# Sparse attention's pairs in another order: narrow and wide query tiles alternate within a group

### Which function is being tuned?

```python
SEL_BLOCK, N_SEL_BLOCKS, WINDOW_2 = 64, 16, 512
n_sel = min(N_SEL_BLOCKS, S // SEL_BLOCK)          # 8: with 512 tokens every block is selected
...
p_sel = masked_softmax(jnp.einsum('bghtd,bgtkd->bghtk', qg, k_g), (pos <= t[:, None])[:, :, None])
o_sel = jnp.einsum('bghtk,bgtkd->btghd', p_sel.astype(v_g.dtype), v_g)
...
p_win = masked_softmax(jnp.einsum('bghtd,bkgd->bghtk', qg, k_w), wmask)
o_win = jnp.einsum('bghtk,bkgd->btghd', p_win.astype(v_w.dtype), v_w)
o = g_blk[..., 0:1] * o_cmp + g_blk[..., 1:2] * o_sel + g_blk[..., 2:3] * o_win
```

### Which lines change?

The list is made in another order. Within a group, the query tiles were 0, 0, 1, 1, 2, 2, 3, 3 (each entry is two pairs, one for each branch). Now they are 0, 3, 0, 3, 1, 2, 1, 2. Widths by pair were four of 1 key tile, four of 2, four of 3, four of 4; they are now 1 1 4 4 1 1 4 4 2 2 3 3 2 2 3 3. The pairs themselves, their instructions and all waits are as before.

```diff
-        npairs = [(g, t, hp, b) for g in range(NSA_G) for t in range(NT) for hp in range(2) for b in range(2)]
+        mixed = [(t, hp) for narrow, wide in ((0, 3), (1, 2)) for hp in range(2) for t in (narrow, wide)]
+        npairs = [(g, t, hp, b) for g in range(NSA_G) for t, hp in mixed for b in range(2)]
         n_np = len(npairs)
```

### What does the profiler show before the change?

How to read it: one execution, slowest core, us unless ns; L and a number is a source line. 1 busy time by engine, 2 the same in 40 slices (tenths; PEclk the granted TensorE clock), 3 DMA queues, 4 the chain that set the end, 5 groups by cost and what they waited for, 6 DMA issues and landing times.

```text
span 1743.2 us, 27720 instructions
## 1 busy us (share of the span) xinstructions
PE 1710.2 (98%) x10482; PEld 1519.5 (87%) x10482; DVE 970.9 (56%) x1638; ACT 825.8 (47%) x1667; POOL 966.6 (55%) x703
## 2 busy tenths in 40 slices
PE   8999999999999999999999999999999999999998
PEld 6988887888888998999888978888988889989996
DVE  4345665244438861686058469984333498428832
ACT  4224553332335552455256358874543466426642
POOL 4544332334544874677347459982842458648862
PEclk9999999999999999999999999999999999999999
DMA  6422122123341433233334340002531223323331
GB/s 226 119 76 61 49 73 58 49 62 105 106 169 51 119 116 115 74 98 124 118 100 140 97 109 2 13 27 73 172 107 61 83 64 113 118 73 112 107 121 49
DMA packets 222902, 161.57 MB, mean 93 GB/s; under 512 B 9769, under 2 KB 197425, under 8 KB 222770
## 3 DMA queue, kind: packets, MB, share of 16 engines
q1 hardware_dynamic: 221712, 158.73, 29.9%
q10 hardware_dynamic: 1058, 1.07, 0.2%
HBM read 155.57 MB, written 2.11 MB: 90 GB/s over the span
## 4 chain that ended last, share of the span: by engine, by line
PE 85%; DVE 8%; issue 3%; ACT 2%; POOL 1%; DMA 0%; DVEq 0%; SPq 0%; ACTq 0%
PE psum L365 26%; PE psum L367 26%; PE psum L366 26%; DVE nprobL L2872 2%; DVE stat L2865 1%; PE psum L1173 1%; PE psum L451 1%; PE psum L2786 1%; DVE ffn_quarters L2072 1%; DVE ffn_tl L2082 1%; PE psum L1184 1%; PE psum L1196 1%; PE psum L1250 1%; PE psum L1232 0%; DVE oT L2883 0%
## 5 line engine op out<-in xcount | busy, mean ns | idle before, releaser
L352 POOL TENSOR_TENSOR w_low<-ring,w_high 128x1024 fp32r<-128x1024 f32 (+2 forms) x223 | 488.6, 2202 | 536.1 <-ACT w_high L344 535.8
L365 PE MATMUL psum<-hT,w_high 128*128 128x256 f32 (+1 forms) x1120 | 380.8, 340 | 0.0
L367 PE MATMUL psum<-hT,w_low 128*128 128x256 f32 (+1 forms) x1120 | 375.3, 335 | 0.0
L366 PE MATMUL psum<-hL,w_high 128*128 128x256 f32 (+1 forms) x1120 | 375.2, 335 | 0.0
L344 ACT ACTIVATE w_high<-ring 128x1024 fp32r<-128x1024 f32 (+2 forms) x223 | 211.5, 954 | 299.2 <-PE psum L367 289.7
L367 PEld LDWEIGHTS psum<-hT,w_low 128*128 128x128 f32 x1120 | 212.6, 190 | 22.0
L365 PEld LDWEIGHTS psum<-hT,w_high 128*128 128x128 f32 x1120 | 212.9, 190 | 19.4 <-DVE hL L470 0.2
L366 PEld LDWEIGHTS psum<-hL,w_high 128*128 128x128 f32 x1120 | 212.9, 190 | 19.1
L1841 POOL TENSOR_TENSOR w_low<-ffn_sums,w_high 128x512 fp32r<-128x512 f32 x120 | 164.1, 1381 | 74.0 <-ACT w_high L1836 73.9
L1841 POOL TENSOR_TENSOR w_low<-ring,w_high 128x512 fp32r<-128x512 f32 x120 | 164.5, 1384 | 47.5 <-ACT w_high L1836 46.0
L365 PE MATMUL psum<-ffn_th,w_high 128*128 128x256 f32 x640 | 181.7, 284 | 5.7 <-POOL w_low L1841 2.8
(11 more groups left out here) (447 smaller groups left out, 3721.5 us busy)
## 6 DMA issues: line engine op xcount, KB each, us to landing
ring<-in_w_in SPq DMA_DIRECT2D x58, 512.0 KB, 3.5
ring<-in_ffn_w_up SPq DMA_DIRECT2D x44, 512.0 KB, 3.7
ring<-in_w_gate SPq DMA_DIRECT2D x22, 512.0 KB, 3.7
ring<-in_w_up SPq DMA_DIRECT2D x22, 512.0 KB, 4.7
ring<-in_w_down SPq DMA_DIRECT2D x20, 512.0 KB, 4.0
ring<-in_ffn_w_down SPq DMA_DIRECT2D x20, 512.0 KB, 3.9
ring<-in_nsa_w_in SPq DMA_DIRECT2D x18, 512.0 KB, 3.4
ring<-in_ca_wkv SPq DMA_DIRECT2D x16, 512.0 KB, 3.6
```

The costliest lines, as they stand in the source:

```text
L352: nc.gpsimd.tensor_tensor(tile_view(w_low, n, SPLIT), tile_view(ring, n, RING), tile_view(w_high, n, SPLIT), ALU.subtract).then_inc(w_lo, 1)
L365: nc.tensor.matmul(ps, lhsT=sh, rhs=mh, start=first, stop=False)
L366: nc.tensor.matmul(ps, lhsT=sh, rhs=ml_, start=False, stop=False)
L367: return nc.tensor.matmul(ps, lhsT=sl, rhs=mh, start=False, stop=last)
```

### How fast was the old version?

| | before |
|---|---|
| time, median of 3 runs | 1747.66 us (1745.26 to 1747.93) |
| profiled execution's own time | 1744.97 us |
| its span | 1743.2 us |
| PE busy | 1710.2 us (98%) |
| DVE busy | 970.9 us (56%) |
| ACT busy | 825.8 us (47%) |
| POOL busy | 966.6 us (55%) |
| the chain that ended last, by engine | PE 85%, DVE 8%, issue 3%, ACT 2%, POOL 1% |

### What was expected?

DVE and POOL, nearly tied, were taken to bound the pair stage. About 1.0 us less in each of four groups, 4 us, less about 0.5 us given back in the first, made 1747.7 - 3.5 = 1744.2 us; range 1737 to 1750.

### Did it help?

Run time stayed within half a per cent, up by 0.26%.

| | before | after |
|---|---|---|
| time, median of 21 runs each | 1745.38 us (1743.08 to 1748.02) | 1750.46 us (1746.91 to 1753.35) |
| ratio to before | | 1.0026, 95% interval 1.0020 to 1.0032 |
| profiled execution, its span | 1744.97 us, 1743.2 us | 1747.05 us, 1745.3 us |
| DVE busy, POOL busy over the span | 970.9 us, 966.6 us | 970.7 us, 965.8 us |
| mean granted clock of the profiled execution | 0.997 | 0.998 |

The change made the kernel slower by 0.26%, about 5 us at the median. The profiled execution, one of the shortest of its 21, is only 2.1 us longer than that of before, so two things are to be explained: the 2.1 us, and what the median has beyond them. The median of 3 runs that the prediction started from, 1747.66 us, was 2.3 us above the one of 21 runs.

The account below looks back on a forecast made before the run.

Parts of the forecast that it names:

- The wide low parts lost their waits: DVE's wide low parts after short peaks wait 0.51 and 0.66 us for ACT's high part; the new order gives it time.
- about 1.0 us less in each of four groups: Pair stage: DVE's idle time shrinks as drain waits of 1.2 us a group go, not all won; 4 us in all.
- about 0.5 us is given back: First group: wide pairs now come before the pipeline is full, costing about 0.5 us, an estimate.
- the sum: Whole kernel: 4 us won over four groups, about 0.5 us given back in the first, so 1747.7 - 3.5 = 1744.2 us.
- POOL, named as nearly as busy as DVE: Pair stage: POOL busy 32.58 us of a 35.0 us group, DVE 32.47; its 1.29 us chunks now fall beside wide pairs.
- The way to the other side: Double banks stall an engine 0.5 to 0.66 us per width change, seven a group for four; some 7 us, 1755; slower 0.20.

### Why was the prediction wrong?

The forecast was a gain of 3.5 us, to 1744 us with a range of 1737 to 1750; the median measured is 1750.46 us, 5.1 us above before (ratio 1.0026, interval 1.0020 to 1.0032). The forecast started from 1747.7 us, a median of 3 runs; over 21 runs the kernel before took 1745.4.

**The main cause.** ACT copies a pair's transposed probabilities as their high part, and DVE then subtracts that to get the low part. In the new order a wide pair's exponentials (1.45 us on ACT) stand ahead of a narrow pair's high part, and DVE, which needs that high part for the narrow low part, has only 0.91 us of narrow work to bridge it. It waits 0.83 us there and 0.68 us at the next such place, and a group takes 35.62 us where it took 35.0. The same narrow stretch leaves PE idle for 0.81 and 0.27 us, and in some executions TensorE's granted clock then falls from 2.4 to 1.2 GHz for some 3.5 us, which makes that group 37.16 us long, 1.5 us more. At the head of the stage, too, the clock went down a second time in four of the six traces whose third pair is wide, another 1.5 us (first group 35.38 us in place of 33.90).

The parts add up. Counted from the stage's first peak to the end, the trace before took 712.4 us. The first trace of the change, with neither of these two extra stretches, took 2.2 us more; the second, with one of each, 5.1 us more, which is what the median shows. The order in the last three groups alone made the kernel 2.2 us slower at the median (ratio 1.0018), that in the first alone 1.3 us (ratio 1.0003, not told from zero); what their sum lacks, 1.5 us, has the size of one fall's price. With six needless matmuls in PE's idle stretch of each of the last three groups the slowdown was 2.7 us in place of 5.0 on the same chip.

This last run tests that the clock falls because PE is idle there: none of its 11 executions took over 1751 us, where 13 of 28 of the change did. That the wait for the high part is what makes a group longer is read from the traces: no run moved the high part ahead of the exponentials, or added a bank.

**What held.** The wide low parts lost their waits of 0.51 and 0.66 us, as forecast; an order that keeps four-tile pairs at the end of a group kept them (0.51 and 0.67 us). That DVE is the bound is not shown by any run: in all four orders tried the group's length and the sum of DVE's waits moved together within 0.1 us, but DVE's work was the same in all, so that they had to.

**The step that failed first: "about 1.0 us less in each of four groups".** It summed the waits that would go, about 1.2 us, and looked for new ones only on the side of wide low parts behind narrow peaks. The mirror of that, a narrow low part behind wide exponentials, was not looked at. It is visible beforehand, from durations alone: a wide peak is followed on ACT by two exponentials of 0.7 us each and by their accumulator reads, and whatever narrow work DVE has behind that peak is shorter. Of DVE's waits in a group, 1.61 us went (0.51, 0.66 and 0.44) and 2.28 came: 0.83 and 0.68 for narrow high parts behind wide exponentials, 0.58 in the drain, where a high part of two tiles now stands behind exponentials of three, and 0.19. Measured, a group takes 0.64 us more, not 1.0 less.

**The second step: "about 0.5 us is given back" at the head.** It named the place rightly: the first wide scores come as the third pair, with nothing else in the pipeline, while PE is granted 1.2 GHz (the second pair's peak to the third's took 2.68 us, before 1.52). The size depends on the execution. With the new order in the first group alone, and the clock at 1.2 GHz in two stretches, the first two groups together took 68.72 us where they took 67.26, 1.5 us more. With one stretch the first group is 1.5 us shorter, so that next to nothing would be given back, an estimate from these two lengths. The 0.5 us lies between; what it left out is the clock.

**What was not in the sum at all: the clock.** The profile before shows a fall of the granted clock to 0.5 at the head of the stage and none inside it; its longest idle stretch of PE inside a steady group was 0.48 us. A forecast that moves work so that PE gets idle for longer must carry the price of a fall, 1.5 us here, times how often it comes. The Trainium skill, "TensorE: Matmul & The Clock Gate", section "A second HAM failure mode: psum-queue depth-cycling", describes this kind of loss: a kernel that cycles through its PSUM banks leaves PE short idles between groups of matmuls, and its clock goes down and up again. The traces here agree as to the kind: the fall comes behind two waits of PE for banks to come free, 0.81 and 0.27 us. It does not come each time: these two waits stand eleven times in four traces, and a fall behind three of them.

**POOL, named as nearly as busy as DVE, was no bound.** Start to start, POOL's instructions and their gaps fill about 34 of a group's 35.0 us, more than its 32.6 us of busy time tell. The Trainium skill, "Perfetto Trace Analysis", section "GPSIMD Engine Instruction", advises to time that engine by the spacing of starts, since the span of one of its instructions in a profile is unreliable. Read so, POOL looks tighter than DVE, which stands waiting for 1.6 us of the group. But with 2.1 us of POOL's work taken out of each group, a group of the old order stayed at 34.97 us and one of the new at 35.63.

**The way to the other side** was a stall of 0.6 us at each change of width, three more changes and so 1.8 us a group, 1755 us in all. (It set seven changes against four; with the step from one group to the next counted in both, it is eight against four.) The direction was right, the rule was not. With one and four tiles alone alternating a group took 36.01 us, with two and three alone 35.53, with both 35.62, though the last has the most changes. What seems to count is which engine's wide work stands ahead of which other's narrow work. But that did not forecast the second half either: 35.2 us at most were expected of it. Why it costs nearly as much as both together is only partly answered: it keeps the old order's waits, 0.51, 0.67 and 0.44 us, and adds two of 0.33 and 0.31. That these halves do not add up was measured, not predicted by anything here.

**What stays open.** How often the clock falls is known from few traces: inside the stage it was seen in two of the three traces of kernels with the full new order and PE's idle stretch left open, and not in the one with the new order in the last three groups. The rest rests on the spread of the times, and part of that spread is not the stage's: its first peak starts anywhere from 1030.7 to 1033.4 us, in kernels that are the same up to there. What decides between one low stretch and two at the head is open. So is which engine bounds a group.

### What carries over to other kernels?

In a software pipeline with in-order engines, check an order of work by asking, at each step, what the consumer can do while the producer is in its longest instruction: putting small beside large evens out the sums and takes away the cover. Even sums were no gain here; in the old order a large step stood mostly beside a large step of its neighbour engine. And look for the longest idle stretch of PE that a new order makes: where the clock may fall behind it, its price is larger than the stretch, and a trace without the fall is no proof that the median has none. When two traces of one kernel differ, measure from a mark at the start of the changed stage before explaining the difference by the change: here 2.7 us of 5.6 lay ahead of it.

### What did the runs show of the hardware?

The clock fell behind idle stretches of PE of 0.81 and 0.27 us that lay 0.8 us apart, in some executions and not in others, of one and the same kernel, and behind three of eleven such stretches in all. (The executions of the change spread over 1746.91 to 1753.35 us, those of before over 1743.08 to 1748.02.) One fall lasted some 3.5 us at 1.2 GHz and cost 1.5 us. At the head of the stage the same order had one such stretch in some traces and two in others, and its first group then took 33.9 or 35.4 us. Matmuls whose result nobody uses, put into the idle stretch, made the kernel faster: 1749.26 us at the median against 1751.49 us on the same chip.
